# Paired 2 MB expert loads, and four changes of order, in a two-layer hybrid decoder trunk

## The diff under test

Expert units are stored and loaded two at a time: one transfer of 2 MB, 16 KB for each partition, into two neighbouring slots of a ring of 10. The half units take the same order of blocks as the full ones; the first step of a pair has an order of its own. Behind the last step the half units come ahead of the full ones. The list of experts with more tokens than slots is made behind the first step's splits instead of ahead of the first one. In the mixer some convolution taps move to later places, and layer 0 has one weight split behind the convolution's output instead of ahead of it. The functions are cut to their core:

```diff
-RING = 9
+RING = 10
+def step_units(s):
+    if s == STEPS:
+        return [(s - 1, 4), (s - 1, 5)]
+    if s == 0:
+        return [(s, b) for b in range(4)]
+    if s % EC == 0:
+        return [(s, 0), (s, 1), (s - 1, 4), (s - 1, 5), (s, 2), (s, 3)]
+    return [(s, 0), (s - 1, 4), (s - 1, 5), (s, 1), (s, 2), (s, 3)]
 def expert_plan():
-    plan = []
-    for s in range(STEPS + 1):
-        now, down = s < STEPS, s > 0
-        plan += [(FULL, s, 0)] * now + [(FULL, s - 1, 4), (FULL, s - 1, 5)] * down + [(FULL, s, b) for b in (1, 2, 3) if now]
-        plan += [(HALF, s, b) for b in range(4) if now] + [(HALF, s - 1, 4), (HALF, s - 1, 5)] * down
-    return plan
+    plan = [(role, *u) for s in range(STEPS) for role in (FULL, HALF) for u in step_units(s)]
+    return plan + [(role, *u) for role in (HALF, FULL) for u in step_units(STEPS)]
...
-            for m, (role, s, b) in enumerate(PLAN):
+            for m in range(0, len(PLAN), 2):
...
-                    old_role, old_s, old_b = PLAN[m - RING]
+                    old_role, old_s, old_b = PLAN[m + 1 - RING]
...
-                sp.dma_start(raw_slot(m), one(experts_v, expert[r] * ITEM + (s % EC) * 6 + b)).then_inc(expert_loaded(m)[0], 16)
+                at_block = UNITS.index((s % EC, b)) // 2
+                sp.dma_start(raw_pair(m), two(experts_v, expert[r] * (ITEM // 2) + at_block)).then_inc(expert_loaded(m)[0], 16)
...
# ScalarE, mixer
+                act.wait_ge(*at(l, "conv_mixed", 1))
+                round_y(l, 6, bank[3])
                 if l == 0:
                     split_hi(act, c + WIN_UNITS + 4, 0)
-                act.wait_ge(*at(l, "conv_mixed", 1))
-                round_y(l, 6, bank[3])
...
# ScalarE, experts: order within a step, ahead of the half gate
                 if s + 1 < STEPS:
-                    expert_hi(s + 1, 0)
-                if s < STEPS:
-                    expert_hi(s, 4)
-                    act_half_gate(s)
-                    expert_hi(s, 5)
+                    for u in step_units(s + 1)[:2]:
+                        expert_hi(*u)
+                act_half_gate(s)
...
# VectorE, mixer
-                    some_taps((0, 8, 7, 7, 7, 7, 7, 6, 0)[q])
+                    some_taps((0, 8, 7, 6, 6, 5, 4, 3, 0)[q])
                 scale_probs(0)
-                some_taps(4)
+                some_taps(2)
                 scale_probs(1)
                 split_lo(dve, c + WIN_UNITS + 2, 0)
+                some_taps(5)
...
+                rest_y(l, 6, bank[3], 6)
                 if l == 0:
                     split_lo(dve, c + WIN_UNITS + 4, 0)
-                rest_y(l, 6, bank[3], 6)
...
# VectorE, experts
-            in_order(gates_sorted, gates)
...
-            dve.tensor_copy(table[:, 0:8], listed).then_inc(table_made, 1)
...
-            expert_lo(0, 0)
+            for u in step_units(0)[:2]:
+                expert_lo(*u)
+            in_order(gates_sorted, gates)
...
+                if s == 0:
+                    list_those_over()
...
# TensorE, end of the experts
+            turn_full(STEPS - 1)
+            pe.wait_ge(full_lo, STEPS)
+            turn_half(STEPS - 1)
+            pe.wait_ge(half_copied, STEPS)
+            for u in step_units(STEPS):
+                times_half(*u)
...
+            for q in range(4):
+                scatter_half(q, FINAL_BANKS[q], True, False)
+            for u in step_units(STEPS):
+                times_full(*u)
...
+            for q in range(4):
+                scatter_full(q, FINAL_BANKS[q], False, True).then_inc(scattered, 1)
```

More of the change, by code:

```diff
@@ L50, with expert_units @@
 SLOTS = {FULL: P, HALF: P // 2}
-RING = 9
-def expert_plan():
-    plan = []
-    for s in range(STEPS + 1):
-        now, down = s < STEPS, s > 0
-        plan += [(FULL, s, 0)] * now + [(FULL, s - 1, 4), (FULL, s - 1, 5)] * down + [(FULL, s, b) for b in (1, 2, 3) if now]
-        plan += [(HALF, s, b) for b in range(4) if now] + [(HALF, s - 1, 4), (HALF, s - 1, 5)] * down
-    return plan
+RING = 10
[7 more added lines that the diff above has]
+    return [(s, 0), (s - 1, 4), (s - 1, 5), (s, 1), (s, 2), (s, 3)]
+def expert_units():
+    units = [u for s in range(EC) for u in step_units(s)]
+    return units + [(EC - 1, 4), (EC - 1, 5)]
+UNITS = expert_units()
+def expert_plan():
+    plan = [(role, *u) for s in range(STEPS) for role in (FULL, HALF) for u in step_units(s)]
+    return plan + [(role, *u) for role in (HALF, FULL) for u in step_units(STEPS)]
 PLAN = expert_plan()
@@ L267, in loads_before, with raw_pair @@
             return sum(1 for c in range(MOE_BASE) if c % RAW == slot) if slot < RAW else 0
+        def raw_pair(m):
+            r = m % RING
+            return raw[:, r:r + 2, :] if r < RAW else raw_more[:, r - RAW:r - RAW + 2, :]
         def expert_loaded(m):
-            return raw_loaded[m % RING], 16 * (loads_before(m % RING) + m // RING + 1)
+            slot = m % RING // 2 * 2
+            return raw_loaded[slot], 16 * (loads_before(slot) + m // RING + 1)
         def full_unit(s, block):
@@ L280, in over_loaded @@
             slot = k % RAW
-            main = sum(1 for m in range(len(PLAN)) if m % RING == slot)
+            main = sum(1 for m in range(0, len(PLAN), 2) if m % RING == slot)
             return raw_loaded[slot], j * (16 * ITEM // RAW) + 16 * (loads_before(slot) + main + k // RAW + 1)
@@ L375, in one, with two @@
                 return view[bass.ds(n, 1)].rearrange("o p n -> p (o n)")
+            def two(view, n):
+                return view[bass.ds(n, 1)].rearrange("o p u n -> p (o u) n")
             load_unit(sp, c, 0, fg_v[0])
@@ L414, in _ @@
                 with sp.Fori(0, n_over) as j:
-                    e = sp.value_load(table[0:1, bass.ds(j + 4, 1)], min_val=0, max_val=NE - 1)
+                    e = [sp.value_load(table[0:1, bass.ds(j + 4, 1)], min_val=0, max_val=NE - 1) for _ in range(2)]
                     for k in range(ITEM):
+                        n = UNITS.index((k // 6, k % 6))
+                        source = one(experts_v[:, :, n % 2, :], e[n % 2] * (ITEM // 2) + n // 2)
                         sp.wait_ge(lo_done, j * ITEM + (OVER_BASE + k - RAW + 1))
-                        sp.dma_start(raw[:, k % RAW, :], one(experts_v, e * ITEM + k)).then_inc(raw_loaded[k % RAW], 16)
+                        sp.dma_start(raw[:, k % RAW, :], source).then_inc(raw_loaded[k % RAW], 16)
             for q in range(4):
@@ L735, in _, with copy_full, copy_y_half @@
                 round_x(0, q, FINAL_BANKS[q])
-            expert_hi(0, 0)
-            for s in range(STEPS + 1):
+            for u in step_units(0)[:2]:
+                expert_hi(*u)
+            def copy_full(s):
+                act.wait_ge(multiplied, full_unit(s, 5) + 1)
+                act.activation(y_full[:, 0:512], bank[4][:, :], ACT.Copy).then_inc(y_copied_act, 1)
+            def copy_y_half(s):
+                act.wait_ge(half_used, halves_used(s, 5))
+                act.activation(y_half[:, :], bank[6][:, :], ACT.Copy).then_inc(y_half_copied, 1)
+            for s in range(STEPS):
                 n, i = s // EC, s % EC
@@ L740, in _ @@
                     round_full(s - 1)
-                if s < STEPS:
-                    for b in (1, 2, 3):
-                        expert_hi(s, b)
+                for u in step_units(s)[2:]:
+                    expert_hi(*u)
                 if s and i == 0:
[L745 to L753, removed]
+                    copy_full(s - 1)
+                act_full(s)
+                if i == 2:
+                    act.wait_ge(g_turned, n + 1)
+                    act.activation(pick_gt[:, :], bank[3][:, :], ACT.Copy).then_inc(g_copied, 1)
+                if i > 2 and n + 1 < PAIRS:
+                    round_x(n + 1, i - 3, 3)
                 if s:
@@ L1129, in _ @@
                 rest_x(0, q, FINAL_BANKS[q])
-            in_order(gates_sorted, gates)
[L1132 to L1152, removed]
-            dve.tensor_copy(table[:, 0:8], listed).then_inc(table_made, 1)
+            def list_those_over():
+                room = const_ap("room8")
+                link(dve.tensor_tensor(beyond, rank_sorted, room.unsqueeze(1).broadcast_to([P, NT, NE]), ALU.subtract))
+                link(dve.tensor_tensor(square8(above), square8(at_place), over_rows(key), ALU.mult))
+                link(dve.tensor_reduce(counts, square8(above), AX, ALU.add))
+                link(dve.scalar_tensor_tensor(out=over, in0=room, scalar=8.0, in1=const_ap("ones")[:, 0:NE], op0=ALU.mult,
+                                              op1=ALU.add))
+                link(dve.tensor_scalar(over, over, 7.5, None, ALU.add))
+                link(dve.tensor_tensor(over, counts, over, ALU.is_gt))
+                link(dve.memset(hot, 0.0))
+                link(dve.tensor_tensor_scan(upto, over, hot, 0.0, ALU.add, ALU.add))
+                link(dve.memset(listed, 0.0))
+                link(dve.tensor_copy(listed[:, 0:1], upto[:, 7:8]))
```

(131 more changed lines are left out.)

37 lines of the change are left out of this document (15 added, 22 removed).

## What the kernel has to compute

```python
def conformer_conv(u, dw_w, dw_b, ln_g, ln_b, pw_w):      # 31 taps, 256 channels
    a, gate = u[..., :CONV_CH], u[..., CONV_CH:]
    h = a * jax.nn.sigmoid(gate)
    h = lax.conv_general_dilated(h, dw_w[:, None, :], window_strides=(1,),
                                 padding=[(CONV_WIDTH - 1, 0)],
                                 dimension_numbers=('NWC', 'WIO', 'NWC'),
                                 feature_group_count=CONV_CH) + dw_b
    ...
def mixer(h, w_in, ret_gn_g, sinks, dw_w, dw_b, ln_g, ln_b, pw_w, w_out):
    z = h @ w_in
    ...
    return jnp.concatenate([y_ret, y_swa, y_conv], axis=-1) @ w_out

def swiglu(h, w_gate, w_up, w_down):
    return (jax.nn.silu(h @ w_gate) * (h @ w_up)) @ w_down

def moe(h, w_router, w_gate, w_up, w_down):               # 8 experts, the best 2 for each token
    ...
    for e in range(N_EXPERTS):
        y = y + gates[:, e:e + 1].astype(t.dtype) * swiglu(t, w_gate[e], w_up[e], w_down[e])
    return y.reshape(B, S, D)

def reference(x, ...):
    for l in range(DEPTH):                                # DEPTH = 2
        h = rmsnorm(x, norm_mix_g[l])
        x = x + mixer(h, ...)
        h = rmsnorm(x, norm_ffn_g[l])
        x = x + (swiglu(h, ...) if l % 2 == 0 else moe(h, ...))
    return rmsnorm(x, final_norm_g)
```

## The kernel as it stood

| what | value |
|---|---|
| median of 3 runs | 1335.76 us (1333.78 to 1336.32) |
| the profiled execution's own time | 1335.61 us |
| span of its profile | 1333.8 us |
| mean granted TensorE clock | 0.982 |
| TensorE busy | 1262.5 us (95%) |
| VectorE busy | 764.0 us (57%) |
| ScalarE busy | 603.5 us (45%) |
| one `w_hi` of an expert unit (ScalarE) | 1915 ns |
| one `w_lo` of an expert unit (VectorE) | 2292 ns |
| one `w_lo` of a unit of the other stages | 2349 ns |
| expert loads | 336, 1024 KB each, 12.2 us from issue to landing (median) |
| 660 to 860 us: TensorE busy, DMA share, GB/s | 198.51 of 200 us, 0.99, 413 |

### One profiled run, no edit

How to read it: one execution, slowest core, us unless ns; L and a number is a source line. 1 busy time by engine, 2 the same in 40 slices (tenths; PEclk the granted TensorE clock), 3 DMA queues, 4 the chain that set the end, 5 groups by cost and what they waited for, 6 DMA issues and landing times.

```text
span 1333.8 us, 16874 instructions
## 1 busy us (share of the span) xinstructions
PE 1262.5 (95%) x6685; PEld 897.8 (67%) x6685; DVE 764.0 (57%) x726; ACT 603.5 (45%) x648; POOL 94.2 (7%) x118
## 2 busy tenths in 40 slices
PE   8969999998979689999999999999999999999996
PEld 7957999997977366666555666665565665566552
DVE  6986544445995656455554555555555555555443
ACT  5444433334353444445543454443455455354442
POOL 2701000000530100000000000000000000000000
PEclk9989999999989989999999999999999999999999
DMA  9521555553400499999998999999999999999992
GB/s 376 175 95 63 203 182 186 185 192 130 157 0 1 194 398 407 421 422 421 421 422 371 422 421 422 421 420 422 378 421 421 421 420 422 368 422 420 421 421 97
DMA packets 60361, 419.48 MB, mean 314 GB/s; under 512 B 8474, under 2 KB 8704, under 8 KB 9600
## 3 DMA queue, kind: packets, MB, share of 16 engines
q1 hardware_dynamic: 60288, 418.50, 77.8%
HBM read 417.43 MB, written 1.05 MB: 314 GB/s over the span
## 4 chain that ended last, share of the span: by engine, by line
PE 64%; DVE 15%; DMA 12%; ACT 6%; issue 3%; SPq 0%; POOL 0%; DVEq 0%; ACTq 0%
PE bank L1570 15%; PE bank L1296 11%; PE bank L1576 9%; PE bank L1590 9%; DMA raw<-in_experts 8%; PE bank L1498 5%; PE bank L1595 4%; DVE w_lo L1158 4%; DVE conv L879 4%; DMA raw_more<-in_experts 3%; ACT w_hi L701 3%; PE bank L1377 3%; DVE w_lo L294 3%; PE bank L1553 1%; PE bank L1624 1%
## 5 line engine op out<-in xcount | busy, mean ns | idle before, releaser
L1158 DVE TENSOR_TENSOR w_lo<-raw,w_hi 128x2048 fp32r<-128x2048 f32 x113 | 258.7, 2292 | 138.9 <-ACT w_hi L701 138.5
L701 ACT ACTIVATE w_hi<-raw 128x2048 fp32r<-128x2048 f32 x113 | 216.1, 1915 | 135.1 <-PE bank L1570 47.1
L1570 PE MATMUL bank<-w_hi,t_hi 128*128 128x512 f32 x448 | 181.1, 404 | 11.6 <-DVE w_lo L1158 11.6
L294 DVE TENSOR_TENSOR w_lo<-raw,w_hi 128x2048 fp32r<-128x2048 f32 x59 | 138.4, 2349 | 78.0 <-ACT w_hi L290 78.0
L1570 PE MATMUL bank<-w_hi,t_lo 128*128 128x512 f32 x448 | 177.8, 397 | 0.0
L1570 PE MATMUL bank<-w_lo,t_hi 128*128 128x512 f32 x448 | 177.7, 397 | 0.0
L1158 DVE TENSOR_TENSOR w_lo<-raw_more,w_hi 128x2048 fp32r<-128x2048 f32 x55 | 126.1, 2292 | 71.0 <-ACT w_hi L701 70.7
L290 ACT ACTIVATE w_hi<-raw 128x2048 fp32r<-128x2048 f32 x59 | 112.9, 1914 | 52.4 <-PE bank L1498 31.3
L701 ACT ACTIVATE w_hi<-raw_more 128x2048 fp32r<-128x2048 f32 x55 | 105.3, 1915 | 65.1 <-DMA raw_more<-in_experts 26.3
L1590 PE MATMUL bank<-raw,t_half 128*64 128x512 f32 x592 | 132.7, 595 | 0.0
L1296 PE MATMUL bank<-t_hi,w_hi 128*128 128x256 f32 x416 | 118.9, 286 | 5.0 <-DVE t_lo L854 5.0
(11 more groups left out here) (253 smaller groups left out, 1961.8 us busy)
## 6 DMA issues: line engine op xcount, KB each, us to landing
raw<-in_experts SPq DMA_DIRECT2D x225, 1024.0 KB, 12.2
raw_more<-in_experts SPq DMA_DIRECT2D x111, 1024.0 KB, 12.2
raw<-in_w_in SPq DMA_DIRECT2D x18, 1024.0 KB, 5.1
raw<-in_ffn_w_gate SPq DMA_DIRECT2D x11, 1024.0 KB, 4.9
raw<-in_ffn_w_up SPq DMA_DIRECT2D x11, 1024.0 KB, 4.9
raw<-in_ffn_w_down SPq DMA_DIRECT2D x11, 1024.0 KB, 4.9
raw<-in_w_out SPq DMA_DIRECT2D x8, 1024.0 KB, 5.0
const<-in_constants SPq DMA_DIRECT2D x1, 1308.0 KB, 11.2
```

What stands on the lines that cost most here:

```text
L294: dve.tensor_tensor(w_lo[:, c % SPLIT, :], raw[:, c % RAW, :], w_hi[:, c % SPLIT, :].bitcast(F32), ALU.subtract).then_inc(lo_done, 1)
L701: act.activation(w_hi[:, c % SPLIT, :], raw_slot(m), ACT.Copy).then_inc(hi_done, 1)
L1158: dve.tensor_tensor(w_lo[:, c % SPLIT, :], raw_slot(AT[FULL, s, block]), w_hi[:, c % SPLIT, :].bitcast(F32), ALU.subtract).then_inc(lo_don ...
L1570: ins = pe.matmul(bank[i][:, :], t, w[b][:, k, i, :], start=(block == 0 and k == 0 and (a, b) == (0, 0)), stop=(block == 3 and k == 1 and ...
```

## On the chip

The edit saved 1.7% of the run time.

The changed kernel takes 1313.23 us as the median of 4 runs (1312.53 to 1314.31), the kernel before 1336.04 us (1333.78 to 1336.37). The ratio is 0.9834, with a 95% interval of 0.9817 to 0.9851: 22.8 us less. The profiled execution took 1313.79 us, and its span is 1312.0 us against 1333.8.

The account below looks back on a forecast made before the run. The prediction took the expert stage as balanced between TensorE and the loads, with TensorE binding once loads speed up. Its terms, 4 + 2 + 3 + 3 + 4 + 2 = 18 us saved, gave 1318 us, range 1307 to 1329.

Parts of the forecast that it names:

- A pair of experts is balanced between TensorE (212 us) and the loads (209 us): Expert stage: a pair takes about 213 us, against roughly 212 us of TensorE's own work and 209 us of loading.
- a higher rate gives 4 us in three pairs and 2 us in the first seven steps: Expert stage: faster loads give about 1.3 us per pair until TensorE binds, plus 2 us in seven load-following steps without scatter.
- the guess of 1 to 2%: Expert loads, flat at 421 GB/s: larger pieces raise the rate by only 1 to 2%.
- The expert products start 6 us earlier: Start of expert stage: moving VectorE's list operations gains some 6 us; later 2 MB landing and new list place return half, leaving 3.
- The end: End of expert stage: half products came last, behind full ones waiting for splits; the new order hides the splits, 3 us.
- Taps: Mixers: ten fewer taps between each layer's splits, 4.6 us at 0.46 each; counted as 2 us a layer, 4 in all.
- The split in layer 0: Layer 0's mixer: moving the weight split of 2.3 us gives 2 us.
- The way to a slower kernel: Expert stage: slots freed in twos and ScalarE's late third split starve TensorE, 27 us over 27 steps, about 1345 us; slower 0.04.

## Review

### Why the prediction was right, and which of its terms were off

The forecast was 1318 us with 1307 to 1329; the kernel takes 1313.2. The sum of 18 us became 22.8. The main cause of the measured outcome is that waits left TensorE's path in two places. In the mixers VectorE's convolution taps no longer hold up the softmax: with the taps alone put back the kernel took 1322.8 us, 6.7 us more by the ratios. Behind the router the loads and splits hold up TensorE 12.6 us less by the traces, through the order of units and splits (6.8 us), the tenth slot (4.0 us) and, with the old order, ring and loads, the list (3.1 us), rather than through the larger transfers: with single 1 MB loads in 8 KB pieces, in the same order and ring, the kernel took 1314.45 us, as fast as the change. The time came out close in part because misses cancelled: the order and the tenth slot, which the sum left out, made up for a loss by the pairs, which it left out too.

- *A pair of experts is balanced between TensorE (212 us) and the loads (209 us); a higher rate gives 4 us in three pairs and 2 us in the first seven steps.* The balance was right and the floor nearly: the period fell from 213.0 and 213.7 us to 211.0 in both pairs measured. That is 4.6 us in two pairs, 1.5 us in the last five steps, and 6.2 us from the router's product to the first scatter step, which includes the term below. The rate did rise, by 1.4% (421.5 to 427.5 GB/s), inside the guess of 1 to 2%, and larger pieces alone are worth about 7 us (2 MB transfers in 8 KB pieces have a ratio of 0.9886, in 16 KB pieces 0.9834). The step that failed is the one that made the rate the cause of the gain. The coarser grain, two slots freed at once, takes about 8 us (single 1 MB loads in 8 KB pieces have 0.9826), and the sum put it at nothing. What moved the stretch from the router's product to the last half products was not in the sum at all: the new order of units and splits, 6.8 us in the trace (with the old order, old ring and single loads it took 852.1 us, with the new order 845.3), and the tenth slot, 4.0 us (845.3 to 841.3 us, with the kernel at 0.9857 and 0.9826).
- *The expert products start 6 us earlier, half of it kept: 3 us.* The start came 6.1 us earlier, counted from the router's product (28.6 to 22.5 us). With the old order, ring and loads 3.1 us of this are kept, but nothing measurable in the changed kernel: with the list ahead of the splits again it took 1314.78 us, ratio 0.9831. The loads start no earlier, and TensorE catches up with them.
- *The end: 3 us, the splits hidden behind half products.* The mechanism is right: with the old order of the end alone put back the kernel is 4.5 us slower (1318.84 us). But compared with the kernel before, the stretch behind the last step's half products shrank by only 0.3 us (39.2 to 38.9), as the new order of half blocks had first delayed the last split. A term of the change was priced without another that undoes it.
- *Taps: 2 us a layer, at 0.46 us a tap, as TensorE is close behind VectorE.* The term is mis-sized, and the first error is in the price. The 0.46 us was read from the first six taps of the chain; the ten taps that moved took 6.8 us in layer 0, 0.68 us each, as taps beside a working GpSimd take up to 0.95 us. Of the 6.8 us, 5.0 reach the start of the softmax, so the rest of the path was close behind, but not as close as counted; part comes back at the later taps, and both layers together give 6.7 us. TensorE's busy share had looked full in both kernels (30 of 30 us from 30 to 60 us), yet the chain of before ran through the taps; the wait that they cause comes behind these products, from 70 to 80 us, where TensorE is busy 2.2 us before and 6.3 us with the change.
- *The split in layer 0: 2 us.* The stall of ScalarE's and VectorE's split between two output products is gone, but most of it had been hidden: in the last quarter of the output projection the kernel before took 5.85 us for 24 products from 117.47 us on, while the changed one has 36 products in 8.39 us from 111.60. The lead grows from 2.8 us at the second quarter (103.31 and 100.50 us) to 3.3 us at the residual's update (123.35 and 120.01): 0.5 us. This was read from the two traces and not run alone.
- *The way to a slower kernel*, slots that come free in twos and a third split that waits for the half gate, exists in one of its halves: the pairs cost about 8 us against single loads at the same piece size, and the higher rate pays for most of them. The late third split cost nothing in the steps that TensorE sets: they take 28.59 us as before.

Between the router's product and the last half products four differences lead from the kernel before to the changed one: 3.1 us for the list, 6.8 for the order, 4.0 for the tenth slot, and 1.5 lost by going from single 8 KB loads to paired 16 KB ones (841.3 to 842.8 us). They must add up to the whole 12.3 us, as each starts where the last one ended, so the sum proves nothing. The whole kernels are a second measure and give 6.4 us for the order, 4.1 for the tenth slot and 1.1 lost by the pairs; the last is within the spread, so whether paired 16 KB loads are any slower than single 8 KB ones is open.

Ahead of the router about 1.3 us lie at the end of the dense part, which the change doesn't touch. There the clock differed: in the kernel before the granted clock was 0.66 from 313 to 318 us and 24 products took 7.37 us, where 24 such products take 5.58 at the full clock; in the changed kernel it was 1.00 from 305 to 325 us. Runs with the same code up to there have the router's product anywhere from 429.6 to 432.7 us, so 1.3 us isn't more than the spread between executions.

The Trainium skill's page "DMA: Bandwidth & Descriptors", section "Specifications", puts the fabric's ceiling at 435 GB/s for the 16 engines and one core's limit on HBM at about 358. The traces agree with the first, as 427.5 GB/s with 16 KB pieces stays below it; the second was exceeded in every run here, each on one core, so the measured rate decides.

### What to carry to other kernels

Where loads and the tensor engine are within 1 to 2% of each other, a higher rate and fewer pauses of the loads reach the same floor. So ask what empties the queue of loads (how many slots, when each comes free, which split stands ahead of what the next product needs) before making transfers larger: bigger pieces brought 1.4% of rate, and the grain that came with them took it away. Price an operation where it stands: the taps that moved cost 0.68 us each and not the 0.46 of the first ones. Price changes of order together, not one by one: here one change of order cost the end 5 us and another returned them, and the list's move was worth 3 us in the old arrangement and nothing in the new one. And an engine that shows as fully busy is not thereby the one that sets the time; the chain of waits had named VectorE before the change.

### What the runs showed of the hardware

- The same bytes in 2 MB transfers move at 427.5 GB/s in pieces of 16 KB and at 421.5 in pieces of 8 KB. That is 16384 / (427.5 / 16) = 613 ns a piece against 2 x 8192 / (421.5 / 16) = 622 ns for two, so about 9 ns for each piece saved. Single 1 MB transfers in 8 KB pieces run at the same 421.5, so the size of the transfer doesn't matter here, only that of the piece.
- The same operation of VectorE on 128x256 float32 (a tap) took 0.47 us with GpSimd idle (41 to 44 us in the kernel before), 0.58 us beside GpSimd's operations on 128x80 (46 to 50 us) and 0.95 us beside those on 128x256 (57 to 64 us).
- A wait of 5 us of TensorE near the end cost more than itself. In the run with the end's order undone the granted clock was 1.00 up to 1284 us, 0.78 in the idle 5 us and 0.71 in the 8 us behind them, a mean of the 2.4 GHz level and the 1.2 GHz one, and 24 products took 7.78 instead of 5.79 us. The Trainium skill's page "TensorE: Matmul & The Clock Gate", section "What's actually happening", has the clock fall to 1.2 GHz when the engine idles; this trace agrees. In the mixer it goes the same way: with the taps at their old places TensorE was busy 3.0 us from 70 to 80 us and had a granted clock of 0.66 in the 10 us behind, in the changed kernel 6.3 us and 0.98.
